# PEER expert gathers: rows of experts picked exactly twice on a core are fetched once, and the fetching lane makes a second dot product for the other token

## What was changed

Every lane's pick gets a number. In 28 of the 32 tiles (all but 0, 1, 3 and 5) the picks are entered into a 128x128 table on the chip, by products of one-hot matrices: the first key picks the row, the second the column, and the entries are summed. A second half of the table sums the gates. Each pick then reads its cell: if the sum less its own number is the number of exactly one other pick, the two are a pair. If the lower numbered one lies in an owner tile (even tiles 2 to 28) and the higher in tile 7 or later, the higher one's row number is put out of bounds, so that its row isn't fetched. The owner's lane makes a second dot product, with the h1 of the other token, which TensorE spreads for each owner tile, and GpSimd adds the second gate to the mixing matrix. Gathers 0 to 6 are issued as before; gathers 7 to 31 wait for the row numbers of the search. h1 is copied from PSUM to SBUF.

```diff
+OWNERS = tuple(range(2, LATE[0] - 1, 2))
+KEPT = PAIRS
+OTHERS = tuple(g for g in range(KEPT, TILES) if g not in OWNERS)
+ENTRIES = tuple(sorted(OWNERS + OTHERS))
+RANK = {g: n for n, g in enumerate(OWNERS + OTHERS)}
+N_ENTRIES, N_OWNERS = len(ENTRIES), len(OWNERS)
+FIRST_BATCH = sum(g < TOPK for g in ENTRIES)
+KEPT_OWNERS = sum(g < KEPT for g in OWNERS)
+ID0 = 8192.0
+GROUPS = N_ENTRIES // 4
...
-        h1T, = reuse(qpT, (J, P))
+        h1T, gate_rows = reuse(qpT, (J, P), (N_OWNERS, T))
+        token_rows, = reuse(own_h, (N_OWNERS, T))
+        key2, = reuse(prob, (2, 2 * N_KEYS))
+        table = tap[:, :, :].rearrange("p c t -> p (c t)")
+        h1_rows = rows_sb[:, 0:D]
+        key1T_places = ([ckv[:, t, :] for t in range(3)] + [qp[:, n * 512:(n + 1) * 512] for n in range(2)]
+                        + [rows_sb[:, D + n * 512:D + (n + 1) * 512] for n in range(2)])
+        iota, mine = count[:, 0:N_KEYS], count[:, N_KEYS:N_KEYS + TILES]
         ps = [psum[:, b * 512:(b + 1) * 512] for b in range(8)]
-        h1_rows = psum[:, 4 * 512:8 * 512]
+        spread_rows_psum = psum[:, 4 * 512:8 * 512]
...
+        first_pass_out = ring[:, RING - 1, :]
+        def key1(n):
+            if n < FIRST_BATCH:
+                return square[:, (n % 4) * N_KEYS:(n % 4 + 1) * N_KEYS]
+            return first_pass_out[:, (n - FIRST_BATCH) * N_KEYS:(n - FIRST_BATCH + 1) * N_KEYS]
+        def key1T(n):
+            return key1T_places[n // 4][:, (n % 4) * P:(n % 4 + 1) * P]
...
+        def make_key2(engine, n):
+            g = ENTRIES[n]
+            for c, weight in enumerate((mine, gate)):
+                engine.tensor_scalar(key2[:, n % 2, c * N_KEYS:(c + 1) * N_KEYS], iota, key[:, 1, g:g + 1],
+                                     weight[:, g:g + 1], ALU.is_equal, ALU.mult
+                                     ).then_inc(key2_made[g // TOPK], 1)
...
-            def gather(o, table, index, done):
-                pool.indirect_dma_start(o, None, table, bass.IndirectOffsetOnAxis(ap=index, axis=0)).then_inc(done, 16)
-            for g in range(LATE[0]):
-                if g % TOPK == 0:
-                    pool.wait_ge(rows_ready, g // TOPK + 1)
+            def number(lo, tiles, step, first):
+                nc.gpsimd.iota(count_i[:, N_KEYS + lo:N_KEYS + lo + step * (tiles - 1) + 1:step], [[P, tiles]],
+                               base=int(ID0) + P * first, channel_multiplier=1).then_inc(counted, 1)
+            nc.gpsimd.iota(count_i[:, :], [[1, N_KEYS + TILES]], base=0, channel_multiplier=0).then_inc(counted, 1)
+            pool.wait_ge(counted, 1)
+            number(OWNERS[0], N_OWNERS, 2, 0)
+            number(OTHERS[0], len(OTHERS) - 2, 2, N_OWNERS)
+            number(LATE[0], 2, 1, N_ENTRIES - 2)
+            pool.wait_ge(counted, 4)
+            nc.gpsimd.tensor_copy(count[:, :], count_i[:, :]).then_inc(count_ready, 1)
+            def gather(o, pieces, index, done):
+                table = peer_uv.rearrange("e (h n) -> (e h) n", h=pieces) if pieces > 1 else peer_uv[:, :]
+                pool.indirect_dma_start(o, None, table, bass.IndirectOffsetOnAxis(ap=index, axis=0),
+                                        bounds_check=pieces * N_KEYS * N_KEYS - 1, oob_is_err=False).then_inc(done, 16)
+            def gather_pair(g):
                 wait_pair_free(pool, g)
-                gather(pair(g), peer_uv[:, :], rows[:, g:g + 1], gathered[g % PAIRS])
-            half_rows = peer_uv.rearrange("e (h n) -> (e h) n", h=2)
-            quarter_rows = peer_uv.rearrange("e (h n) -> (e h) n", h=4)
-            eighth_rows = peer_uv.rearrange("e (h n) -> (e h) n", h=8)
+                gather(pair(g), 1, rows[:, g:g + 1], gathered[g % PAIRS])
+            pool.wait_ge(rows_ready, 1)
+            for g in range(KEPT):
+                gather_pair(g)
+            def make_key1(n):
+                g = ENTRIES[n]
+                nc.gpsimd.tensor_scalar(key1(n), iota, key[:, 0, g:g + 1], None, ALU.is_equal).then_inc(key1_made, 1)
+            pool.wait_ge(count_ready, 1)
+            pool.wait_ge(gated, 1)
+            for n in range(FIRST_BATCH):
+                if n >= 4:
+                    pool.wait_ge(key1_turned, n - 3)
+                make_key1(n)
+                if n >= 2:
+                    pool.wait_ge(tabled, n - 1)
+                make_key2(nc.gpsimd, n)
+            latest = max(n for n in range(N_LOADS) if n % RING == RING - 1)
+            pool.wait_ge(used[STREAM[latest][0]], STREAM[latest][1] + 1)
+            pool.wait_ge(keys_ready, 2)
+            for n in range(FIRST_BATCH, N_ENTRIES):
+                make_key1(n)
+            def join_mixing(g):
+                i = OWNERS.index(g)
+                pool.wait_ge(mixing_ready, g + 1)
+                pool.wait_ge(partner_weighed, i + 1)
+                nc.gpsimd.tensor_tensor(mixing[:, g, :], mixing[:, g, :], gate_rows[:, i, :], ALU.add
+                                        ).then_inc(mixing_joined, 1)
+            pool.wait_ge(rows_ready, 2)
+            for g in range(KEPT, LATE[0]):
+                if g - PAIRS in OWNERS:
+                    join_mixing(g - PAIRS)
+                gather_pair(g)
             for i, g in enumerate(LATE):
+                if g - PAIRS in OWNERS:
+                    join_mixing(g - PAIRS)
                 wait_pair_free(pool, g)
-                gather(slot("u", g), half_rows, late_rows[:, i:i + 1], late_u_landed[i])
-            gather(slot("v", LATE[0]), half_rows, late_rows[:, 2:3], next_to_last_v_landed)
-            gather(slot("v", LATE[1])[:, 0:D // 2], quarter_rows, late_rows[:, 3:4], last_v_landed[0])
+                gather(slot("u", g), 2, late_rows[:, i:i + 1], late_u_landed[i])
+            gather(slot("v", LATE[0]), 2, late_rows[:, 2:3], next_to_last_v_landed)
+            gather(slot("v", LATE[1])[:, 0:D // 2], 4, late_rows[:, 3:4], last_v_landed[0])
             for h in range(2):
                 lo = (2 + h) * D // 4
-                gather(slot("v", LATE[1])[:, lo:lo + D // 4], eighth_rows, late_rows[:, 4 + h:5 + h], last_v_landed[1 + h])
+                gather(slot("v", LATE[1])[:, lo:lo + D // 4], 8, late_rows[:, 4 + h:5 + h], last_v_landed[1 + h])
+            for g in OWNERS:
+                if g > LATE[1] - PAIRS:
+                    join_mixing(g)
...
+            def add_to_table(n):
+                pe.wait_ge(key1_made, n + 1)
+                batch = ENTRIES[n] // TOPK
+                pe.wait_ge(key2_made[batch], 2 * (n + 1 - batch * FIRST_BATCH))
+                mm(ps[2][:, 0:2 * N_KEYS], key1(n), key2[:, n % 2, :], start=n == 0, stop=n == N_ENTRIES - 1
+                   ).then_inc(tabled, 1)
+            def turn_key1(n):
+                group = n // 4
+                if n % 4 == 0 and group >= 3:
+                    pe.wait_ge(key1T_copied, group - 2)
+                nc.tensor.transpose(ps[4 + group % 3][:, (n % 4) * P:(n % 4 + 1) * P], key1(n), ident
+                                    ).then_inc(key1_turned, 1)
+            def look_up(n):
+                pe.wait_ge(key1T_copied, n // 4 + 1)
+                if n >= 2:
+                    pe.wait_ge(lookup_read, n - 1)
+                width = 2 * N_KEYS if ENTRIES[n] in OWNERS else N_KEYS
+                mm(ps[(3, 7)[n % 2]][:, 0:width], key1T(n), table[:, 0:width], start=True, stop=True
+                   ).then_inc(looked_up, 1)
+            pe.wait_ge(h1_copied, J)
+            for n in range(FIRST_BATCH):
+                add_to_table(n)
+                turn_key1(n)
+            for n in range(FIRST_BATCH, N_ENTRIES):
+                add_to_table(n)
+            pe.wait_ge(table_copied, 1)
+            pe.wait_ge(sc_copied, 2)
+            for n in range(FIRST_BATCH):
+                look_up(n)
+            for n in range(FIRST_BATCH, N_ENTRIES):
+                turn_key1(n)
+            for n in range(FIRST_BATCH, N_ENTRIES):
+                look_up(n)
             mm(out_most, ident, h1_alpha[:, 0:MOST_W], start=True, stop=False)
             mm(out_rest, ident, h1_alpha[:, MOST_W:W], start=True, stop=False)
             def v_part(g, j, lo, n):
                 return slot("v", g).rearrange("p (q j n) -> p j q n", q=4, j=J)[:, j, lo:lo + n]
+            def turn_token_rows():
+                pe.wait_ge(token_rows_ready, 1)
+                for i in range(0, N_OWNERS, J):
+                    n = min(J, N_OWNERS - i)
+                    last = nc.tensor.transpose(ps[3][0:n * T, i // J * P:(i // J + 1) * P],
+                                               token_rows[:, i:i + n, :].rearrange("p i t -> p (i t)"), ident)
+                last.then_inc(token_rows_turned, 1)
+                pe.wait_ge(token_rowsT_copied, 1)
+            def spread_partner_h1(i):
+                if i:
+                    pe.wait_ge(used["u"], OWNERS[i - 1] + 1)
+                for j in range(J):
+                    last = mm(ps[4 + j][:, :], token_rowsT[rows_of(i % J), i // J * P:(i // J + 1) * P],
```

(167 more changed lines are left out.)

## The computation

```python
def peer_ffn(x, w_query, sub_keys, expert_u, expert_v):
    ...
    def block(xb):
        q = (xb @ w_query).reshape(PEER_BLOCK, PEER_HEADS, 2, D_HALF)
        s = jnp.einsum('thcd,ckd->thck', q, sub_keys).astype(jnp.float32)
        top_s, top_i = lax.top_k(s, PEER_TOPK)
        cand = top_s[:, :, 0, :, None] + top_s[:, :, 1, None, :]
        ...
        best_s, best_c = lax.top_k(cand, PEER_TOPK)
        ...
        idx = i1 * N_KEYS + i2
        g = jax.nn.softmax(best_s, axis=-1)
        u = expert_u[idx]
        a = jax.nn.gelu(jnp.einsum('thkd,td->thk', u, xb).astype(jnp.float32), approximate=False)
        w = (g * a).astype(xb.dtype)
        return jnp.einsum('thk,thkd->td', w, expert_v[idx])

def reference(x, ...):
    ...
    h = layer_norm(DEEPNORM_ALPHA * h + mixed, ln1_g[layer], ln1_b[layer])
    f = peer_ffn(h.reshape(B * L, D_MODEL), ...)
    h = layer_norm(DEEPNORM_ALPHA * h + f, ln2_g[layer], ln2_b[layer])
    return h[:, N_META:]
```

## Baseline

| | |
|---|---|
| time, median of 3 runs | 435.95 us (435.86 to 436.04) |
| profiled execution: its own time | 436.26 us |
| its span on the slowest core (core 1) | 434.5 us |
| spans of the eight cores | 431.5 to 434.5 us |
| PE, DVE, ACT, POOL busy | 61%, 32%, 12%, 8% of the span |
| data moved, mean rate | 143.50 MB, 330 GB/s |
| chain that ended last, DMA `ring<-in_peer_uv,rows` | 24% of the span |

### Profiler output for the unedited kernel

How to read it: one execution, slowest core, us unless ns; L and a number is a source line. 1 busy time by engine, 2 the same in 40 slices (tenths; PEclk the granted TensorE clock), 3 DMA queues, 4 the chain that set the end, 5 groups by cost and what they waited for, 6 DMA issues and landing times.

```text
span 434.5 us, 4062 instructions; the slowest of 8 cores (431.5 to 434.5 us)
## 1 busy us (share of the span) xinstructions
PE 265.5 (61%) x1720; PEld 114.0 (26%) x1720; DVE 138.9 (32%) x265; ACT 51.1 (12%) x134; POOL 35.2 (8%) x41
## 2 busy tenths in 40 slices
PE   2999999999978899964842525333223313332254
PEld 1344444444334654231310201111001100110022
DVE  5433000000541401030350597324443344234453
ACT  1532000000412300000100021000000000000011
POOL 1000000000000000000031003110111111114000
PEclk9999999999979857986775558555555555555558
DMA  8999999999999999999999999999999999999991
GB/s 236 331 333 340 335 342 339 341 341 326 339 341 343 343 342 330 332 318 338 336 344 349 344 346 347 342 348 350 344 338 335 350 335 344 336 342 358 337 329 64
DMA packets 16241, 143.50 MB, mean 330 GB/s; under 512 B 1836, under 2 KB 2220, under 8 KB 4048
## 3 DMA queue, kind: packets, MB, share of 16 engines
q1 hardware_dynamic: 10832, 75.77, 51.8%
q0 software_dynamic: 5056, 67.11, 44.7%
q10 hardware_dynamic: 336, 0.37, 0.4%
HBM read 142.99 MB, written 0.26 MB: 330 GB/s over the span
## 4 chain that ended last, share of the span: by engine, by line
DMA 42%; PE 40%; DVE 8%; SPq 3%; issue 3%; ACT 1%; POOL 1%; POOLq 0%; DVEq 0%; ACTq 0%
DMA ring<-in_peer_uv,rows 24%; DMA ring<-in_w_pq 9%; DMA ring<-in_peer_uv,late_rows 8%; PE psum L414 7%; PE psum L422 7%; PE psum L381 4%; SPq L328 3%; PE psum L595 3%; DVE ring L1135 3%; PE psum L404 3%; PE psum L581 3%; PE psum L465 2%; PE psum L439 2%; DMA square<-in_rows 2%; PE psum L699 1%
## 5 line engine op out<-in xcount | busy, mean ns | idle before, releaser
L699 PE MATMUL psum<-ring,hT 128*32 128x384 f32 x248 | 44.8, 814 | 120.2 <-ACT hT L840 119.9
L1135 DVE SCALAR_TENSOR_TENSOR ring<-ring,psum 128x2048 f32<-128x2048 f32 x32 | 72.9, 2287 | 96.6 <-DMA ring<-in_peer_uv,rows 95.4
L342 POOL DMA_INDIRECT ring<-in_peer_uv,rows x30 | 28.3, 942 | 345.8 <-DVE rows L1114 217.9
L699 PEld LDWEIGHTS psum<-ring,hT 128*32 128x32 f32 x248 | 6.1, 137 | 133.6 <-ACT hT L840 133.6
L648 PE MATMUL psum<-ring,qpT 128*32 128x256 f32 x256 | 24.9, 535 | 22.5 <-DMA ring<-in_w_pq 21.7
L422 PE MATMUL psum<-ring,hT 128*128 128x512 f32 x64 | 34.9, 626 | 0.0
L414 PE MATMUL psum<-ring,hT 128*64 128x512 f32 x128 | 31.0, 629 | 0.0
L836 ACT ACTIVATE acted<-dot 128x1 f32<-128x1 f32 x32 | 6.5, 203 | 155.2 <-DVE ring L1135 155.2
L976 DVE COPY qp<-psum 128x512 f32<-128x512 f32 x1 | 0.7, 692 | 71.0 <-PE psum L439 71.0
L381 PE MATMUL psum<-square,ckv 36*128 36x512 f32 (+1 forms) x18 | 15.3, 1044 | 8.1 <-DMA square<-in_rows 8.1
L701 PE MATMUL psum<-ring,hT 128*32 128x128 f32 x248 | 19.4, 405 | 0.0
(11 more groups left out here) (207 smaller groups left out, 248.9 us busy)
## 6 DMA issues: line engine op xcount, KB each, us to landing
ring<-in_w_ch SPq DMA_DIRECT2D x16, 1024.0 KB, 20.8
ring<-in_w_wo SPq DMA_DIRECT2D x16, 1024.0 KB, 24.1
ring<-in_w_pq SPq DMA_DIRECT2D x16, 1024.0 KB, 30.0
ring<-in_w_b SPq DMA_DIRECT2D x8, 1024.0 KB, 17.4
ring<-in_w_kvq SPq DMA_DIRECT2D x8, 960.0 KB, 19.2
ring<-in_w_uq SPq DMA_DIRECT2D x3, 768.0 KB, 14.1
ring<-in_x_all SPq DMA_DIRECT2D x2, 1024.0 KB, 9.5
ring<-in_w_uk SPq DMA_DIRECT2D x2, 1024.0 KB, 12.9
```

Of the source, the lines that this page charges most:

```text
L342: pool.indirect_dma_start(o, None, table, bass.IndirectOffsetOnAxis(ap=index, axis=0)).then_inc(done, 16)
L699: mm(out_most[rows_of(j), :], mixing[:, g, :], v_part(g, j, 0, 3), start=False, stop=False)
L1135: nc.vector.scalar_tensor_tensor(out=slot("u", g), in0=slot("u", g), scalar=1.0, in1=h1_rows, op0=ALU.mult, op1=ALU.mult, accum_out=dot[:, ...
```

## Expected

The prediction took the kernel from 241 us on as bound by its gathers. It added a 19 us transfer gap and 2 us for slow first owner tiles to 436, less 9 for skipped rows: 448 us, range 436 to 460.

## Measured

Run time went up by 26.9%.

The changed kernel takes 553.82 us (median of four executions, three of them 552.03 to 554.81), against 436.0 before. The ratio is 1.2688, 95% interval 1.2663 to 1.2713. Three executions fell in the chip's slower state (567.2 us here, with a lower clock on two cores of one die, 450.2 us of the kernel before, and 534.3 us of the later run with the join put ahead), and the ratio and the comparisons between runs leave them out. In the profiled execution the cores' spans are 546.1 to 550.2 us, so no single core is at fault.

The account below looks back on a forecast made before the run.

Parts of the forecast that it names:

- The failed step: Tile loop: first owner tiles with second dots and 4 spreading products free slots slowly, 1 to 2 us; later tiles DMA-bound.
- the price of a product: TensorE products of the search's table entries: 384 columns taken as some 0.64 us, so 256 columns 0.43.
- its ground for a loop bound by gathers: From 241 us on: DMA engines 0.99 busy at 343 GB/s while VectorE works 19 of 50 us.
- the end of the search: Row numbers come out near 292 us, after second pick at 255.1, table entries, two dots, lookups and dependent steps.
- The 16 entries of the second batch: Table entries after the second pick: 16 at half a microsecond each, about 8 us.
- The lookups: 42 small VectorE lookups chained with TensorE: 16 us together; waits for products, 16 transposes and copies add 6.
- the gap: DMA engines idle after gather 6 lands at 274.8 us; data flows again at about 294, 19 us later.
- The rows skipped: Gathers: 4,096 picks over 16,384 experts, some 250 rows skipped on a core, 4.1 MB.
- Their worth: Transfer time saved by skipped rows: 12 us at the DMA rate, counted as 9 for uneven skips.
- The strongest way to the other side: Lookups pipeline well, numbers out by 281, gap 8 us, 12 us of rows saved: 432 us; faster given 0.14.

## Review

### Why the prediction was wrong

The forecast was 448 us with a range of 436 to 460; the kernel took 553.8. The direction was right, and most of the loss was missed: 12 us were forecast, and it was 118.

**The main cause of the measured outcome is the second dot's spread on TensorE, in a tile loop whose steps wait for one another.** Before each owner tile TensorE spreads the other token's h1 with four products of 512 columns, 7.12 us together, and two tiles then take 16.09 us where the gathers need 12.2. With these products alone left out (but for 32 columns), the kernel took 480.1 us in place of 552 to 555. With the second dots kept and the search left out, it took 499.8 us, 64 above the kernel before. With both left out it took what the kernel before takes, 434.9 beside 434.8 us.

**The failed step: "The first owner tiles, with second dots and 4 spreading products each, free slots slowly: 1 to 2 us more. Later tiles stay DMA-bound."** The owner tiles cost 64 us and not 1 to 2 (the search left out), and the later tiles weren't bound by their gathers: from 350 to 400 us the DMA engines of the changed kernel were 0.66 busy. Two things went wrong.

First, the price of a product. The forecast gives none for the four products; the one that it gives, 0.64 us for 384 columns, misreads the row `1.49 PE L686 ... x2` of the kernel before. The line in the kernel makes one product; float32 shows as two instructions for each, and the 112 instructions of the spread are 14 times 4 products. So 384 columns took about 1.28 us at a clock of 0.50, and 512 columns at the same rate would be 1.7; the trace after has 7.12 / 4 = 1.78. By the misread price the four would have cost 3.4 us and the same chain of two tiles 12.4 (estimates), next to the 12.2 of the gathers.

Second, the path. The forecast adds up no cycle of waits; its ground for a loop bound by gathers is VectorE's 19 busy us of 50. In the changed kernel TensorE has 34.5 of 50 us of work, VectorE 20.5, and neither is full; it is the closed chain over TensorE, GpSimd and TensorE again that has no room. It holds 11 us of TensorE and 5 us in which GpSimd first issues the gather for the slot just freed (2.77 us) and only then joins the mixing matrix (1.49 us) that TensorE is waiting for. With the join put ahead of that gather, two tiles took 13.8 us and the kernel 527.7. Gather and join are themselves drawn out here by VectorE's passes over h1, which the change copied to SBUF (the last section has the rows): at the 1.0 and 0.25 us that they take undisturbed, the pair would need about 13 us, an estimate that no run tests.

**The second miss is the end of the search.** It was forecast for 292 us and came at 316.4. The sum had no term for GpSimd: 36 one-hot matrices, mostly at 0.6 to 0.8 us, in a row from 240.9 to 267.4 us, for which VectorE waits 12.8 us. The 16 entries of the second batch took 14.8 us and not 8, since the 256-column product was priced with the same misreading: the 16 products kept TensorE busy for 12.2 us, 0.76 each against 0.43 in the sum. The lookups took 27.4 us and not 22: 0.39 us each on VectorE as forecast, and 11 us of waits for TensorE instead of 6. With the search and the skipping kept and the second dots left out, the kernel took 477.2 us: 42 above the kernel before, against the 10 that the forecast had for these terms (19 for the gap less 9 for the rows skipped).

**The effect of the late start was also told incompletely.** The forecast counted only idle DMA engines. But in the changed kernel VectorE does the lookups ahead of tiles 2 to 6, whose rows were there by about 271, so the whole tile work starts at 318.5 us and not at 259.5. In a loop bound by its gathers that backlog is made good: with the second dots left out VectorE was through with tiles 2 to 7 at 334.7 us, before tile 8 had landed at 337.3. In a loop bound by its own chain it isn't, and all of it comes on top: tile 2 began 53 us later than in the run without the search, and that run's 499.8 us and these 53 are 553.

**What held.** The rows skipped: 250 forecast, 235 on the slowest core (67.11 to 63.25 MB), up to 271 on the others. Their worth: 9 us forecast; with the second dots left out, skipping made the kernel 9.1 us faster (486.3 to 477.2). In the changed kernel nothing of it should arrive, because the DMA engines wait for slots at 0.66 busy; no run tests that by itself. The gap in the transfers held as a mechanism, not in size (19 us forecast): they stop at about 271 us and start at 320, with 5 us more until they are at full pace. VectorE's second passes are free while the gathers bound the loop: with search and spreads left out, so that no row was skipped, and the passes, the joins and the copy of h1 in place, the kernel took 434.9 us beside 434.8.

The strongest way to the other side, 432 us with the row numbers out by 281 us, was far off for the same reasons.

### What to carry to other kernels

To price a new step, count the instructions that one call of the program leaves in the trace before taking a mean from a row, then add up the whole cycle of waits through all engines for one period and hold it against the time of the present bound. Busy shares don't show such a cycle: here no engine was over 69% busy and the cycle still set the pace. When a search saves bytes of a stream, its latency counts from the moment the stream would run dry, and the work that it pushes back counts too: here 9 us of transfers were bought with 51 us of waiting. In the program of an in-order engine, an operation that others wait for belongs ahead of one that waits for a slot.

### What the runs showed of the hardware

GpSimd's work is held up while VectorE runs a pass with both inputs in SBUF. A gather's issue takes about 1 us alone. In the kernel before it took 0.94 us also when it began inside a 2048-element pass of VectorE that read h1 from PSUM (gather at 262.46 us, pass at 261.70). With h1 in SBUF, this is the timeline of the run without second dots, core 1, picked rows:

```profile
378.43 2.35 DVE L1312 SCALAR_TENSOR_TENSOR ring<-ring,keep,rows_sb 128x2048 f32<-128x2048 f32 x1 [3.15 <-DMA ring<-in_peer_uv,rows]
378.68 2.97 POOL L412 DMA_INDIRECT ring<-in_peer_uv,rows  x1 [2.55 <-PE psum L860]
...
384.19 0.99 POOL L412 DMA_INDIRECT ring<-in_peer_uv,rows  x1 [2.54 <-PE psum L860]
384.23 2.35 DVE L1312 SCALAR_TENSOR_TENSOR ring<-ring,keep,rows_sb 128x2048 f32<-128x2048 f32 x1 [3.44 <-DMA ring<-in_peer_uv,rows]
```

Issued 0.25 us behind the start of VectorE's pass the gather takes 2.97 us and ends 0.9 us behind the pass; issued just ahead of it, 0.99. A gather that began 1.2 us into another pass (at 331.35 us) took 1.95 and also ended 0.9 us behind that pass. The join of 128x32 takes 0.24 to 0.26 us where VectorE is idle. In the changed kernel it begins 0.96 us into a pass and takes 1.43 to 1.5 us; in the run without search and spreads one that began 0.09 us into a pass took 2.37. Both end 0.1 us behind the pass. The Trainium skill, "SBUF — State Buffer", section "Who interferes with whom", says that a VectorE instruction with two SBUF inputs contends with a GpSimd instruction that reads SBUF. The rows agree for the join; for the gather's issue they show the same pattern, and what in it is blocked they don't show.

TensorE's granted clock stayed at 0.50 (1.2 GHz) through the loop of the changed kernel, with TensorE busy 34.5 us of every 50, and the spread was paid at that level. During the lookups and transposes from 300 to 320 us it was 0.93. In the kernel before four products of 512 columns took 3.60 us at a clock of 1.00 (from 212.99 us, with 128 rows in place of 32) where the spread's four take 7.12 at 0.50. From 350 to 400 us the clock was 0.50 to 0.57 in every run, so none shows the loop at the higher level.
